# Building the PEER gate weights token-major, four key rows at a time, and transposing them on TensorE

### What does this kernel compute?

```python
def peer(h, w_q, keys, u, v):
    q = (h @ w_q).reshape(B, S, PEER_HEADS, 2, PEER_DK // 2)
    s = jnp.einsum('bshpd,hpkd->bshpk', q, keys)
    s1, i1 = lax.top_k(s[..., 0, :], PEER_TOPK)
    s2, i2 = lax.top_k(s[..., 1, :], PEER_TOPK)
    cand = (s1[..., :, None] + s2[..., None, :]).reshape(B, S, PEER_HEADS, PEER_TOPK * PEER_TOPK)
    top, flat = lax.top_k(cand, PEER_TOPK)
    e = (jnp.take_along_axis(i1, flat // PEER_TOPK, axis=-1) * N_KEYS
         + jnp.take_along_axis(i2, flat % PEER_TOPK, axis=-1))
    g = jax.nn.softmax(top.astype(jnp.float32), axis=-1).astype(h.dtype)
    ...
        act = jnp.einsum('td,tkd->tk', h_b, u[e_b])
        wgt = g_b * jax.nn.gelu(act, approximate=False)
        return jnp.einsum('tk,tkd->td', wgt, v[e_b])
```

### Which lines change?

Four `i1` of one head now share one `Pex` and one `Tmk` tile of 512 columns (12 of each, `Pex` in bf16 instead of f32); the exponentials and the VectorE operations keep their 128 columns and write quarters of it. Heads are the outer loop, `i1` the inner. One matmul per head with the identity as the stationary operand and 512 moving columns adds the head into a reserved PSUM bank, with tokens on the partitions. At the end of a step ScalarE copies the sum to SBUF as bf16; in the following step TensorE transposes it in four blocks into a second reserved bank and ScalarE copies these into `WTs`, which goes out in eight stores per token tile, one after each four steps.

```diff
--- before.py
+++ after.py
@@ -221,6 +221,7 @@
         ps_res = set()
 
         def psum(reserve=False):
+            assert len(ps_res) < 8, "all PSUM banks reserved"
             while True:
                 i = ps_rr[0]; ps_rr[0] = (i + 1) % 8
                 if i not in ps_res:
@@ -884,16 +885,19 @@
                 thr, b_thr = sb(st, "thr", [128, PH], F32)
                 B1, b_B1 = sb(st, "B1", [128, PH, 128], F32)
                 R1, b_R1 = sb(st, "R1", [128, PH, 128], F32)
-                NPT = 6
-                Pex = [sb(st, f"Pex{i}", [128, 128], F32) for i in range(NPT)]
-                Tmk = [sb(st, f"Tmk{i}", [128, 128], BF16) for i in range(NPT)]
-                WTs = [sb(st, f"WTs{i}", [128, 128, 128], BF16) for i in range(1)]
+                NPT = 12
+                Pex = [sb(st, f"Pex{i}", [128, 512], BF16) for i in range(NPT)]
+                Tmk = [sb(st, f"Tmk{i}", [128, 512], BF16) for i in range(NPT)]
+                wtok = [sb(st, f"wtok{i}", [128, 512], BF16) for i in range(2)]
+                WTs = [sb(st, f"WTs{i}", [128, 16, 128], BF16) for i in range(2)]
+                PTOK = psum(reserve=True)
+                PTR = psum(reserve=True)
                 WdT_v = WdT.rearrange("(i1 i2) t -> i2 i1 t", i2=128)
                 ipx = 0
                 for tt in range(NTL):
                     ts_ = slice(tt * 128, (tt + 1) * 128)
                     for g0 in range(0, HP, 4):
-                        pt, pb = psum()
+                        pt, pb = (PTOK, PTR)[(g0 // 4) % 2]
                         for hp in range(g0, g0 + 4):
                             S.op("pe", lambda e: e.matmul(pt[:, (hp - g0) * 128:(hp - g0 + 1) * 128], lhsT=qT[:, hp, ts_],
                                                           rhs=kT[:, hp, :], start=True, stop=True),
@@ -940,32 +944,48 @@
                     for h in range(PH):
                         S.op("dve", lambda e: e.tensor_scalar(out=B1[:, h, :], in0=s_sb[:, 2 * h, :], scalar1=negc[:, h:h + 1],
                                                               scalar2=None, op0=ALU.add), reads=[b_s, b_negc], writes=[b_B1])
-                    wts, wtb = WTs[0]
+                    def tr_pe(gp):
+                        wk, wkb = wtok[gp % 2]
+                        pv = pbf(PTR[0])
+                        for ii in range(4):
+                            S.op("pe", lambda e: e.transpose(out=pv[:, ii * 128:(ii + 1) * 128], in_=wk[:, ii * 128:(ii + 1) * 128],
+                                                             identity=ident_b[:]), reads=[wkb, b_idb], writes=[PTR[1]])
+
+                    def tr_act(gp):
+                        wts, wtb = WTs[(gp // 4) % 2]
+                        pv = pbf(PTR[0])
+                        q4 = (gp % 4) * 4
+                        S.op("act", lambda e: e.copy(out=wts[:, q4:q4 + 4, :], in_=r3(pv[:, 0:512])), reads=[PTR[1]], writes=[wtb])
+                        if gp % 4 == 3:
+                            g16 = gp // 4
+                            S.dma("sp", WdT_v[:, g16 * 16:(g16 + 1) * 16, ts_], wts[:, :, :], reads=[wtb])
+
                     for g in range(32):
                         prev_pending = len(sl_state["pending"])
                         slices_pe()
-                        pt, pb = psum()
-                        for ii in range(4):
-                            i1 = g * 4 + ii
-                            for h in range(PH):
-                                pe_, peb = Pex[ipx % NPT]; tm_, tmb = Tmk[ipx % NPT]; ipx += 1
-                                S.op("act", lambda e: e.activation(out=pe_[:], in_=s_sb[:, 2 * h + 1, :], func=AF.Exp,
-                                                                   bias=B1[:, h, i1:i1 + 1]), reads=[b_s, b_B1], writes=[peb])
-                                S.op("dve", lambda e: e.scalar_tensor_tensor(out=tm_[:], in0=s_sb[:, 2 * h + 1, :],
-                                                                             scalar=R1[:, h, i1:i1 + 1], in1=pe_[:],
+                        if g > 0:
+                            tr_pe(g - 1)
+                        for h in range(PH):
+                            px, pxb = Pex[ipx % NPT]; tm_, tmb = Tmk[ipx % NPT]; ipx += 1
+                            for ii in range(4):
+                                i1 = g * 4 + ii
+                                cs = slice(ii * 128, (ii + 1) * 128)
+                                S.op("act", lambda e: e.activation(out=px[:, cs], in_=s_sb[:, 2 * h + 1, :], func=AF.Exp,
+                                                                   bias=B1[:, h, i1:i1 + 1]), reads=[b_s, b_B1], writes=[pxb])
+                                S.op("dve", lambda e: e.scalar_tensor_tensor(out=tm_[:, cs], in0=s_sb[:, 2 * h + 1, :],
+                                                                             scalar=R1[:, h, i1:i1 + 1], in1=px[:, cs],
                                                                              op0=ALU.is_ge, op1=ALU.mult),
-                                     reads=[b_s, b_R1, peb], writes=[tmb])
-                                S.op("pe", lambda e: e.matmul(pt[:, ii * 128:(ii + 1) * 128], lhsT=tm_[:], rhs=ident_b[:],
-                                                              start=(h == 0), stop=(h == PH - 1)),
-                                     reads=[tmb, b_idb], writes=[pb])
+                                     reads=[b_s, b_R1, pxb], writes=[tmb])
+                            S.op("pe", lambda e: e.matmul(PTOK[0][:, 0:512], lhsT=ident_b[:], rhs=tm_[:, 0:512],
+                                                          start=(h == 0), stop=(h == PH - 1)),
+                                 reads=[tmb, b_idb], writes=[PTOK[1]])
                         slices_act(prev_pending)
-                        if g % 2 == 0:
-                            S.op("act", lambda e: e.copy(out=wts[:, g * 4:(g + 1) * 4, :], in_=r3(pt[:, 0:512])), reads=[pb], writes=[wtb])
-                        else:
-                            S.op("dve", lambda e: e.tensor_copy(out=wts[:, g * 4:(g + 1) * 4, :], in_=r3(pt[:, 0:512])),
-                                 reads=[pb], writes=[wtb])
-                    for g8 in range(8):
-                        S.dma("sp", WdT_v[:, g8 * 16:(g8 + 1) * 16, ts_], wts[:, g8 * 16:(g8 + 1) * 16, :], reads=[wtb])
+                        if g > 0:
+                            tr_act(g - 1)
+                        wk, wkb = wtok[g % 2]
+                        S.op("act", lambda e: e.copy(out=wk[:], in_=PTOK[0][:, 0:512]), reads=[PTOK[1]], writes=[wkb])
+                    tr_pe(31)
+                    tr_act(31)
                 while sl_state["next"] < len(slices) or sl_state["pending"]:
                     pp = len(sl_state["pending"])
                     slices_pe()
```

### Where does the old version spend its time?

How to read it: one execution, slowest core, us unless ns; L and a number is a source line. 1 busy time by engine, 2 the same in 40 slices (tenths; PEclk the granted TensorE clock), 3 DMA queues, 4 the chain that set the end, 5 groups by cost and what they waited for, 6 DMA issues and landing times.

```text
span 19170.4 us, 251937 instructions; the slowest of 8 cores (18895.5 to 19170.4 us)
## 1 busy us (share of the span) xinstructions
PE 12102.1 (63%) x61646; PEld 5310.5 (28%) x62442; DVE 7188.6 (37%) x18335; ACT 6626.1 (35%) x14668; POOL 508.0 (3%) x708
## 2 busy tenths in 40 slices
PE   0000159344468888888453686686686786888884
PEld 0000134222222222222122343343343333333432
DVE  0101201233335555555101345545545555423333
ACT  1111300344434344444001265565575565600001
POOL 0000001000000000000110000000000000000000
PEclk9999979666667777777566776676676776699996
DMA  7887557211100000000343311111111111155553
GB/s 164 200 183 182 149 53 75 73 72 71 69 25 3 3 5 3 3 3 2 70 69 73 43 34 35 36 35 35 35 37 35 37 32 36 34 109 101 93 99 92
DMA packets 1189803, 1201.73 MB, mean 63 GB/s; under 512 B 519826, under 2 KB 1085202, under 8 KB 1159442
## 3 DMA queue, kind: packets, MB, share of 16 engines
q1 hardware_dynamic: 685588, 796.49, 15.5%
q0 software_dynamic: 502784, 389.07, 14.4%
HBM read 1465.44 MB, written 109.05 MB: 82 GB/s over the span
## 4 chain that ended last, share of the span: by engine, by line
PE 47%; DVE 12%; ACT 11%; DMA 10%; issue 9%; SPq 8%; another core or an unknown queue 2%; DVEq 1%; ACTq 0%; POOLq 0%; POOL 0%
PE ps L411 28%; SPq L122 8%; PE ps L958 5%; DMA wo<-w_o 4%; PE ps L693 4%; PE ps L682 4%; PE ps L680 3%; ACT Pex L952 3%; PE ps L814 2%; DMA wtl<-WdT 2%; ACT hxt L397 2%; DMA wad<-w_ada 1%; DVE p L925 1%; DVE cand L911 1%
## 5 line engine op out<-in xcount | busy, mean ns | idle before, releaser
L954 DVE SCALAR_TENSOR_TENSOR Tmk<-s_sb,R,Pex 128x128 bf16<-128x128 f32 x8192 | 2306.3, 348 | 2422.6 <-PE ps L958 1480.5
L952 ACT ACTIVATE Pex<-s_sb,B 128x128 f32<-128x128 f32 x8192 | 2436.6, 390 | 1404.9 <-DVE Tmk L954 1373.3
L958 PE MATMUL ps<-ident_b,Tmk 128*128 128x128 bf16 x8192 | 1898.6, 245 | 1332.8 <-ACT Pex L952 840.0
L411 PE MATMUL ps<-h2T,uT 128*128 128x512 bf16 x7936 | 2019.5, 419 | 176.3 <-ACT wgo L836 167.2
L411 PE MATMUL ps<-vt,wgl 128*128 128x512 bf16 x8028 | 1788.6, 383 | 301.7 <-DVE acc L1011 242.4
L698 DVE TENSOR_TENSOR accs<-accs,Pt 128x512 f32<-128x512 f32 x2080 | 1441.2, 693 | 1137.4 <-ACT Pt L692 1073.6
L692 ACT ACTIVATE Pt<-ps 128x512 bf16<-128x512 f32 x2112 | 1259.0, 597 | 1418.5 <-DVE accs L698 946.2
L958 PEld LDWEIGHTS ps<-ident_b,Tmk 128*128 128x128 bf16 x8192 | 807.9, 101 | 2448.8 <-issue 2416.9
L347 PE MATMUL ps<-scb,wab 128*128 128x2 bf16 x6144 | 177.2, 165 | 2012.0 <-ACT wab L341 2012.0
L411 PEld LDWEIGHTS ps<-h2T,uT 128*128 128x128 bf16 x8192 | 860.7, 106 | 1296.2 <-issue 570.2
L411 PEld LDWEIGHTS ps<-vt,wgl 128*128 128x128 bf16 x8192 | 806.9, 99 | 1283.1 <-issue 335.9
(11 more groups left out here) (199 smaller groups left out, 10661.8 us busy)
## 6 DMA issues: line engine op xcount, KB each, us to landing
wad<-w_ada SPq DMA_DIRECT2D x96, 4096.0 KB, 53.7
nB_x<-x_full SPq DMA_DIRECT2D x64, 2048.0 KB, 8.4
ub<-peer_u POOLq DMA_DIRECT2D x128, 1024.0 KB, 8.1
vt<-peer_v POOLq DMA_DIRECT2D x128, 1024.0 KB, 8.1
wc<-w_in POOLq DMA_DIRECT2D x48, 1024.0 KB, 10.5
wo<-w_o POOLq DMA_DIRECT2D x256, 128.0 KB, 3.2
WgT<-wgo SPq DMA_DIRECT2D x128, 256.0 KB, 2.0
WdT<-WTs SPq DMA_DIRECT2D x64, 512.0 KB, 6.5
```

Source lines behind the costliest of these rows:

```text
L411: S.op("pe", lambda e: e.matmul(pt_ap, lhsT=l, rhs=r, start=(i == 0), stop=(i == n - 1)), reads=reads, writes=[pb])
L952: S.op("act", lambda e: e.activation(out=pe_[:], in_=s_sb[:, 2 * h + 1, :], func=AF.Exp, bias=B1[:, h, i1:i1 + 1]), reads=[b_s, b_B1], wri ...
L954: S.op("dve", lambda e: e.scalar_tensor_tensor(out=tm_[:], in0=s_sb[:, 2 * h + 1, :], scalar=R1[:, h, i1:i1 + 1], in1=pe_[:], op0=ALU.is_g ...
L958: S.op("pe", lambda e: e.matmul(pt[:, ii * 128:(ii + 1) * 128], lhsT=tm_[:], rhs=ident_b[:], start=(h == 0), stop=(h == PH - 1)), reads=[t ...
```

### What were the times without the change?

| what | value |
|---|---|
| time, median of 2 | 19068.48 us (19064.79 to 19072.17) |
| profiled execution | 19171.74 us; span of its slowest core 19170.4 us |
| busy share of the span: PE, DVE, ACT, POOL | 63%, 37%, 35%, 3% |
| L952, exponentials, x8192 | 2436.6 us busy, 390 ns each; 1404.9 us idle before |
| L954, threshold and multiply, x8192 | 2306.3 us busy, 348 ns each; 2422.6 us idle before |
| L958, 128-column matmuls, x8192 | 1898.6 us busy, 245 ns each; 1332.8 us idle before |
| L411, u h matmuls, x7936 recorded | 2019.5 us busy, 419 ns each; 176.3 us idle before |
| ScalarE table loads beside Gelu and Exp, x128 and x120 | 1283 ns each |
| `WTs` copies of 512 columns on ScalarE, x128 | 592 ns each |
| granted TensorE clock of the cores, mean | 0.761 to 0.776 |

### What was predicted before the run?

ScalarE's chain, taking turns with VectorE, was to bound P2a: 54 us plus 10.5 us make 64.5 us for two steps instead of 39.5; over 128 pairs 19,068 + 3,200 = about 22,270 us, range 21,600 to 22,800.

### Did it help?

New time over old: 1.1766, so slower.

| | before | after |
|---|---|---|
| time, median | 19094.92 us (10 runs) | 22459.3 us (11 runs) |
| ratio, 95% interval | | 1.1766 [1.1727, 1.1804] |
| span of the profiled execution, slowest core | 19170.4 us | 22378.7 us |
| stage P2a in it | 10,913 to 16,752: 5,839 us | 10,874 to 20,037: 9,163 us |

The kernel is 17.7% slower. P2a alone grew by 3,324 us; the medians differ by 3,364 us. The stages ahead of it (10,913 and 10,874 us) and behind it (2,418 and 2,341 us) did not grow.

The account below looks back on a forecast made before the run.

Parts of the forecast that it names:

- The turn-taking: In P2a, ScalarE's exponentials and VectorE alternate within a head: 1.02 us a round, 3.36 us a head, 54 us two steps.
- TensorE fits under ScalarE's chain: In P2a, two steps take about 64.5 us, all on ScalarE's chain, and TensorE's work fits under it.
- The size: P2a takes 128 x (64.5 - 39.5) = 3,200 us more; the rest of the kernel stays as it is.
- the rest of ScalarE's chain: In two P2a steps, copies 4.28 us, Gelus 1.28, two table loads of 1.28, four 512-column copies at 0.59: 10.5 us.
- The other side: If turn-taking in P2a did not bind, ScalarE's pair takes 30 us, the kernel about 17,850 us; chance of faster 0.03.

### Why was the prediction right?

The prediction was 22,270 us (21,600 to 22,800) for a kernel that took 22,459 us (before: 19,095). Its mechanism was right, and the main cause of the result is the wait that it named: four exponentials share one `Pex` tile, the scheduler tracks the tile as a whole, and so each exponential behind the first of a tile waits for the VectorE operation that reads the quarter beside it. No data asks for that wait, and with it gone the kernel took 18,214 us instead of 22,459.

- **The turn-taking.** The prediction took 1.02 us for a round from exponential to exponential, from two hand-overs in the trace before, and 3.36 us for a head. The trace after has rounds of 1.01 to 1.03 us and heads of 3.34 us, and the wait stands ahead of 6,144 of the 8,192 exponentials, three in four.
- **That it is this wait.** With a tracker for each quarter of both tiles, and nothing else altered, the changed kernel took 18,214 us instead of 22,459, and ScalarE's wait ahead of the exponentials fell from 3,878 to 26 us. With quarters for `Pex` alone it took 18,590 us, so it is `Pex` and hardly `Tmk`. With the wait put alone into the kernel before, that took 23,707 us (one run), 4,512 more than without.
- **What else the change did.** The two causes stand apart when the stage P2a is laid out in a square:

| P2a, us | layout before | layout after |
|---|---|---|
| each 128-column block tracked by itself | 5,839 | 4,953 |
| `Pex` tracked by fours | 10,426 | 9,163 |

(Slowest core of each; the 4,953 is 4,857 to 5,023 by core. There `Tmk` is tracked by quarters too; with quarters for `Pex` alone it is 5,155.) The wait costs 4,210 us in the new layout, some 200 of them from `Tmk`, and 4,587 in the old one. The layout, with its deeper buffers, gains 886 us without the wait and 1,263 with it. The kernel lost 3,324 us in P2a because it took both. How much of the gain belongs to the 12 tiles and how much to the fewer matmuls was not tried apart.
- **TensorE fits under ScalarE's chain.** It does: M slices of 14.7 to 16.9 us lie under about 27 us of turn-taking in the M step, TensorE was busy for 3,642 of 9,163 us, and the long matmuls waited 5,478 us for VectorE.
- **The size.** Forecast +3,200 us, measured +3,364. The forecast was 128 pairs of steps, each 64.5 us instead of 39.5. The mean of the 120 distances between M slices within a token tile is 64.22 us after: in one pair of 64.28 us, 27.05 + 27.22 = 54.3 us of turn-taking (forecast 54) and 10.0 us of the rest of ScalarE's chain (10.5). Before, that mean is 38.94 us; the 39.5 was read from one distance, a long one. The pairs make 128 x 25.28 = 3,236 of the 3,324 us that P2a grew. The forecast let everything else stay as it is. But from the last M slice of a token tile to the first of the next it took 159.8 us before and 195.1 after, which is 10 us more than the longer pair in it accounts for, some 70 us in seven such places; which operations make them stays open. The errors are small, and in part they cancel.
- **The other side.** For a kernel in which the turn-taking would not bind, the prediction had 17,850 us, from ScalarE's 30 us for two steps. The kernel with all quarters apart, in which it does not bind, took 18,214 us. That forecast lacked TensorE's part: the M step lasts as long as the M slice and the matmuls behind it, 19.2 us in one pair of its trace. On the slowest core the M slices took 15.0 to 19.2 us, and two steps 31.7 us on the mean.

The Trainium skill (ScalarE: Activation LUTs, section What ACT_TABLE_LOAD costs) gives an ACTIVATE with a pointer bias about 280 + 0.833 N ns and says that ACTIVATEs behind one another overlap by about 93 ns. For 128 columns that is, as an estimate by this page, 387 ns and a pace of 294 ns. The trace agrees: 388 ns each, and (9.45 - 0.39)/31 = 0.29 us from start to start where nothing holds them. Turn-taking takes the overlap away: in the kernel after, an exponential that waits starts 1.02 us behind the one ahead of it.

### What carries over to other kernels?

When several small operations are gathered into one wide tile, ask at which grain the program tracks readiness: writing part ii+1 of a tile whose part ii has just been read by another engine is a wait where the whole tile is tracked, although no byte is shared. Price it from the trace as one round, start to start through both engines, against the pace at which either engine runs alone; here it was 1.02 against 0.29 us, three times in four. In the trace after, two engines each waiting for the other, with neither near full, and a count of waits that is a clean fraction of the operations (here 3/4) point to such a tile; tracking its parts apart kept the gain of the wide tile here and dropped the wait.

### What did the runs show of the hardware?

- A hand-over is dearer in one direction than in the other: 15001.01 - 15000.44 - 0.40 = 0.17 us from the end of an exponential to VectorE's start, 0.09 us from VectorE's end to the next exponential. It lies outside both bars of the timeline.
- A wait of VectorE for its own operation ahead is not free: with `Tmk` tracked as a whole it takes (13.11 - 0.35 - 7 x 0.27)/24 = 0.45 us from start to start where it waits and 0.27 us at the 7 changes of tile, where it does not; with `Tmk` in quarters it is (8.97 - 0.35)/31 = 0.28 us, for the same 128 columns. The Trainium skill (VectorE: DVE Perf Modes, section The DRAIN you can't avoid) reports a chain of copies that took the same with a semaphore after each as with one at the end; for these operations the measurement differs, and decides.
- TensorE's granted clock over P2a, a mean of stretches at half and at full clock, was 0.63 in the kernel after (TensorE busy for 40% of the stage) and 0.60 with the wait in the kernel before (44%), the two with turn-taking. It was 0.70 before (76%), 0.73 with all quarters apart (67%) and 0.75 with quarters for `Pex` alone (60%): lower where the engines take turns, but not in the order of the busy share. The clock was not what made the changed kernel slow, since its M slices took 16.9 us at most, under 27 us of turn-taking.
- In the kernel before with the wait added, rounds took 1.02 us beside an M slice and 1.09 us where short matmuls ran beside them. The difference lies between the end of the exponential and VectorE's start, which is 0.17 us in the first case and 0.24 us in the second (14024.46 - 14023.82 - 0.40). Why was not tried.
